# Exponent sums of a state-space scan formed inside a unit instead of between units

**Profiler page.** The page is one execution under the profiler, slowest core; times in us unless marked ns, Lnnn a source line. Parts: engine busy times, 40 slices in busy tenths (PEclk is TensorE's granted clock), DMA queues, the critical chain, the costliest instruction groups (busy, mean ns, idle before and its releaser), DMA issues.

```text
span 1735.3 us, 22489 instructions
## 1 busy us (share of the span) xinstructions
PE 1653.0 (95%) x7552; PEld 1363.9 (79%) x7552; DVE 1357.8 (78%) x1506; ACT 1153.6 (66%) x1321; POOL 49.8 (3%) x59
## 2 busy tenths in 40 slices
PE   6869999999999998999999999999999999999986
PEld 6758788877888876888888888888888888888865
DVE  4775445446697865898998998998989989989975
ACT  4465344445576544787877887787777777877864
POOL 0200000000002600000000000000000000000000
PEclk8979999999999987999999999999999999999998
DMA  8314555543645126699999999999999999999961
GB/s 291 112 70 155 172 173 185 182 165 113 218 146 206 49 97 231 240 372 331 356 377 323 373 369 327 369 363 338 369 355 337 375 338 352 371 348 350 374 252 37
DMA packets 230720, 458.15 MB, mean 264 GB/s; under 512 B 9216, under 2 KB 9728, under 8 KB 230528
## 3 DMA queue, kind: packets, MB, share of 16 engines
q1 hardware_dynamic: 228688, 451.33, 72.4%
q0 software_dynamic: 1008, 4.19, 0.7%
q10 hardware_dynamic: 960, 1.82, 0.3%
HBM read 456.26 MB, written 1.05 MB: 264 GB/s over the span
## 4 chain that ended last, share of the span: by engine, by line
PE 89%; DVE 5%; ACT 4%; issue 1%; DMA 1%; DVEq 0%; SPq 0%; ACTq 0%
PE ps L1695 27%; PE ps L1697 27%; PE ps L1696 27%; PE ps L1903 2%; PE ps L2124 1%; DVE wlo L1077 1%; PE ps L1677 1%; DMA raw<-in_e_w_in_dram 1%; PE ps L2142 0%; PE ps L2143 0%; PE ps L2052 0%; DVE aT_lo L1324 0%; DVE cv L1420 0%; ACT aT_hi L777 0%; ACT whi L596 0%
## 5 line engine op out<-in xcount | busy, mean ns | idle before, releaser
L1603 DVE TENSOR_TENSOR wlo<-raw,whi 128x1024 fp32r<-128x1024 f32 x666 | 790.5, 1222 | 87.4 <-ACT whi L983 68.2
L983 ACT ACTIVATE whi<-raw 128x1024 fp32r<-128x1024 f32 x666 | 692.3, 1058 | 134.0 <-PE ps L1697 133.3
L1695 PE MATMUL ps<-whi,xT_hi 128*128 128x512 f32 (+2 forms) x1248 | 493.3, 395 | 10.7 <-DVE xT_lo L1288 2.8
L1696 PE MATMUL ps<-wlo,xT_hi 128*128 128x512 f32 (+2 forms) x1248 | 489.3, 392 | 0.0
L1697 PE MATMUL ps<-whi,xT_lo 128*128 128x512 f32 (+2 forms) x1248 | 489.3, 392 | 0.0
L1077 DVE TENSOR_TENSOR wlo<-raw,whi 128x1024 fp32r<-128x1024 f32 (+2 forms) x192 | 227.5, 1204 | 176.9 <-ACT whi L596 175.9
L596 ACT ACTIVATE whi<-raw 128x1024 fp32r<-128x1024 f32 (+2 forms) x192 | 194.5, 1026 | 205.7 <-PE ps L1697 194.0
L1695 PEld LDWEIGHTS ps<-whi,xT_hi 128*128 128x128 f32 x1248 | 240.8, 193 | 61.0 <-DVE xT_lo L1288 3.0
L1697 PEld LDWEIGHTS ps<-whi,xT_lo 128*128 128x128 f32 x1248 | 240.4, 193 | 49.3
L1696 PEld LDWEIGHTS ps<-wlo,xT_hi 128*128 128x128 f32 x1248 | 240.6, 193 | 46.9
L1695 PE MATMUL ps<-whi,aT_hi 128*128 128x512 f32 x560 | 226.5, 404 | 7.2 <-DVE aT_lo L1324 7.2
(11 more groups left out here) (332 smaller groups left out, 1229.0 us busy)
## 6 DMA issues: line engine op xcount, KB each, us to landing
raw<-in_o_exp_wd_dram SPq DMA_DIRECT2D x112, 1024.0 KB, 7.1
raw<-in_o_exp_wg_dram SPq DMA_DIRECT2D x111, 1024.0 KB, 7.0
raw<-in_o_exp_wu_dram SPq DMA_DIRECT2D x110, 1024.0 KB, 6.9
raw<-in_o_w_in_dram SPq DMA_DIRECT2D x20, 1024.0 KB, 5.2
raw<-in_e_ffn_wg_dram SPq DMA_DIRECT2D x14, 1024.0 KB, 5.0
raw<-in_e_ffn_wu_dram SPq DMA_DIRECT2D x14, 1024.0 KB, 5.0
raw<-in_e_ffn_wd_dram SPq DMA_DIRECT2D x14, 1024.0 KB, 4.9
raw<-in_e_w_in_dram SPq DMA_DIRECT2D x8, 1024.0 KB, 10.6
```

The source lines that it names most:

```text
L983: a.activation(whi[:, q % SPL, :, :], landing(s, e_is_first, i, n)[:, k:k + HK, :], ACT.Copy).then_inc(s.hi_done, 1)
L1603: v.tensor_tensor(wlo[:, q % SPL, :, :], landing(s, peeled, i, i - base)[:, k:k + HK, :], whi[:, q % SPL, :, :], ALU.subtract).then_inc(s. ...
L1695: pe.matmul(out_ap, lh, rh, start=first, stop=False)
L1696: pe.matmul(out_ap, lh, rl, start=False, stop=False)
```

**Starting point.**

| | value |
|---|---|
| median of 3 runs | 1739.51 us (1739.27 to 1740.48) |
| profiled execution, its own time | 1737.1 us |
| its span in the profile | 1735.3 us |
| PE busy | 1653.0 us (95%) |
| PE weight loads busy | 1363.9 us (79%) |
| DVE busy | 1357.8 us (78%) |
| ACT busy | 1153.6 us (66%) |
| chain that ended last, by engine | PE 89%, DVE 5%, ACT 4% |

**Computes.**

```python
def step(state, inp):
    xc, ac, bc, cc = inp
    cum = jnp.cumsum(ac, axis=1)
    seg = cum[:, :, None] - cum[:, None, :]
    decay = jnp.exp(jnp.where(causal[None, :, :, None, None], seg, -jnp.inf))
    cb = jnp.einsum('btgn,bsgn->btsg', cc, bc)
    y_diag = jnp.einsum('btsg,btsgh,bsghp->btghp', cb, decay, xc)
    y_off = jnp.einsum('btgn,bghpn,btgh->btghp', cc, state, jnp.exp(cum))
    tail = jnp.exp(cum[:, -1:] - cum)
    new_state = state * jnp.exp(cum[:, -1])[..., None, None] + jnp.einsum('bsgn,bsgh,bsghp->bghpn', bc, tail, xc)
    return new_state, y_diag + y_off
```

**Patch.** In each unit that has exponents to form, TensorE forms them behind the unit's state product and ahead of the wait for the masked decays, instead of behind the unit's last product. The same instructions run with the same operands.

```diff
@@ -2046,6 +2046,8 @@
                 else:
                     pe.wait_ge(bk_sb, 5)
                 pe.matmul(ps[:, 7, 0:UW], Btok[:, g, :], xtl[:, i % 2, :], start=True, stop=True).then_inc(st_ps, 1)
+                if i + 2 < UNITS:
+                    spread_sums(i + 2)
                 pe.wait_ge(m_done, i + 1)
                 for j in range(HPU):
                     for c in range(NT):
@@ -2061,8 +2063,6 @@
                 if i == 2:
                     chunk("z3")
                 ssd(i)
-                if i + 2 < UNITS:
-                    spread_sums(i + 2)
             def turn_y(ns):
                 for n in ns:
                     g, t = n // 2, n % 2
```

**Outcome.** The kernel needs nearly the same time, 0.37% more.

The changed kernel takes 1745.51 us (median of 6 runs, 1739.73 to 1747.29) against 1739.07 us for the kernel before (6 runs), a ratio of 1.0037 with a 95% interval from 1.0019 to 1.0055: slower by 3.3 to 9.6 us. The profiled execution of the changed kernel took 1745.35 us, that of the kernel before 1737.1 us.

The account below looks back on a forecast made before the run. The prediction took TensorE to bound the scan and the chain after it. Five units at 1.57 us more (7.85 us), less 1.92 us given back, made +5.9 us: 1745.5 us, range 1742.8 to 1751.5.

Parts of the forecast that it names:

- The stage and its limit: Scan of about 560 to 607 us: the chain after it hangs on TensorE, so its gain or loss reaches the end.
- The cost of a unit: Units 0, 2, 3, 4 and 5: moved sums no longer fill the read-out's hole, 1.57 us more each, 7.85 us.
- Unit 1 is free: Unit 1 of the scan: the z3 projection follows it and needs no read-out, so it adds nothing.
- What is given back: Waits saved: ScalarE's state copy, 0.55 us (unit 0), 0.69 (unit 4); exponentials no longer behind sums, 0.68 (unit 6); 1.92 in all.
- The clock: Units 2 to 5: TensorE idles about 1.7 us in each 5.8 us, yet its clock was expected to hold.
- What a fall costs: Units 2 to 5: a clock fall to 1.2 GHz would cost some 4 us for each unit it catches.
- The sum: Whole kernel: 7.85 us lost less 1.92 us given back, +5.9 us; slower by over 0.2% given chance 0.84.
- Slack for the other engines: VectorE and ScalarE get slack that may shorten the tail by a microsecond or so.
- The other side: Products with the decays wait at each unit for masks or state copy; sums fill this: about 1737.5 us; faster, chance 0.03.

**Why the prediction was right in its sum, and where a step missed.**

The scan of layer 1 runs in eight units. The main cause of the measured slowdown, 1745.51 against 1739.07 us (ratio 1.0037, 1.0019 to 1.0055): VectorE's read-out of a unit's result banks, for which the next unit's state product waits, used to be covered by the exponent sums, some 1.5 us, behind the unit's last product. With the sums behind the state product, TensorE's weight loads stand idle for 1.70 us ahead of it. With the state product sent to another bank and the wait for the read-out moved behind it and the sums, the new order took 1736.63 us against 1737.87 us before (ratio 0.9996, 0.9987 to 1.0005): the loss was gone. The old order with the same edit took 1736.57 us, so the edit is no gain of its own.

- **The stage and its limit.** The prediction said that all behind the scan hangs on TensorE, so what the scan loses reaches the end. Right: from the read-out of unit 6 to the end both traces take 1132.0 us.
- **The cost of a unit.** The prediction took 1.57 us, the length of the sums, for each of units 0, 2, 3, 4 and 5. The mechanism was right and the size a little high: units 2 and 3 grew by 1.40 and 1.39 us at a full clock (4.34 to 5.74 us and 4.22 to 5.61 us). The stretch from the last product to the next state product is set by the read-out and kept its length (in unit 3, 2.00 us before, 2.01 us after). The stretch ahead of it, from the state product to the last product, grew by 1.38 us (2.22 to 3.60 us). In it the weight loads behind the sums begin 1.49 us after the first load of the sums (588.99 to 590.48 us); the 1.57 us of the prediction run to the end of the last load instead. The loads of the 16 products with the decays took 1.79 us from their start to the next load, against 1.89 us before.
- **Unit 1 is free.** Right: from its state product through the z3 projection it took 14.83 us before and 14.84 us after, as the projection needs no read-out.
- **What is given back.** The prediction counted 0.55, 0.69 and 0.68 us for the waits for ScalarE's copy of the state at units 0, 4 and 6. All three are gone. Unit 6 became 0.76 us shorter (4.98 to 4.22 us), and unit 0 grew by only 0.65 us. In unit 0 the sums had not covered the read-out to its end in the kernel before: the next state product stood 0.23 us behind them. The profile puts this wait down to GpSimd, but that product's own input from GpSimd was long there, and its load at 566.97 us followed the end of VectorE's read (566.17 + 0.69 = 566.86 us) by the same 0.11 us as elsewhere.
- **The clock.** Here a step failed. The prediction expected it to hold, since it had held with TensorE busy 2.79 of 4.10 us. In the profiled execution it fell to 0.50 (1.2 GHz) within units 4 and 5, after units 2 and 3 had been busy for 4.44 of 5.74 us and 4.28 of 5.61 us, and both took 7.2 us instead of 5.6: 3.15 us in all. One shorter stretch that had held was no evidence for four units in a row with such an idle time in each. The kernel before showed a counter-example right behind that stretch: unit 7, which no sums precede, already had the open read-out of 1.70 us, and the clock fell to 0.50 behind it:

```profile
604.54 0.30 PEld L2048 LDWEIGHTS ps<-xtl,Btok 128*128 128x128 f32 x2 [1.70 <-issue]
```

Windows behind it (length, TensorE busy, granted clock, DMA share, GB/s):

```profile
605.00:607.00 2.00, 2.00 (x19) 0.92 0.00 0
607.00:609.00 2.00, 1.92 (x7) 0.50 0.00 0
```

- **What a fall costs.** The prediction named some 4 us for each unit that a fall to 1.2 GHz catches. That was off too: it was 1.6 us a unit, since the clock came back within each. When unused matmuls filled the idle time ahead of the state products of units 3 to 6, the clock stayed at full there, the units took 5.54 to 5.56 us, and the kernel took 1742.35 us against 1737.87 us (1.0021, 1.0011 to 1.0031). In the trace of that run the scan was 4.44 us longer than before outside the one unit with a fall of the clock, and 1.53 us in that unit. So the open read-out by itself makes the kernel slower; the clock comes on top in some units. Why it falls behind one such unit and not behind another stays open. The Trainium skill says in "TensorE: Matmul & The Clock Gate", "What's actually happening", that TensorE's clock is gated by its own recent activity and that activity releases the throttle; the runs agree as far as they go, with 0.76 and 0.77 as the clock of units 4 and 5 with the idle time open and 1.00 with it filled, in one profiled execution of each.
- **The sum.** The prediction's +5.9 us (on 1739.51 us that is 1745.4, not 1745.5) stands beside +6.4 us of the medians, with an interval from 3.3 to 9.6 us. That it came so close is in part luck, as two errors have opposite signs: in the trace the open read-out less the given-back waits came to 4.7 us, not 5.9, and the clock, put at nothing, to 3.15 us in that execution.
- **Slack for the other engines.** The prediction allowed a microsecond for a shorter tail. None shows: behind the read-out of unit 6 both traces take 1132.0 us. But the same stretch took from 1130.4 to 1134.9 us in the five profiled kernels, so one trace of each could not show a microsecond.
- **The other side.** The prediction's way to a faster kernel was that waits for masks or for the state's copy at each unit would take the sums in. The masks were never waited for, and the copy at three units only, 1.92 us in all.

**What to carry to other kernels.**

Work that an in-order engine does between two dependent steps may be all that hides the answer of another engine. Before moving it, read off the hole from the last product to the release of the next one (here 1.70 us, which the kernel before already showed at the one unit that had no sums to cover it) and ask what will fill it in the new place. What made the two orders cost the same here was a buffer of its own for the product that waits, so that the wait moves behind the work. A hole that returns in every iteration can have a second price in the clock: look at the granted clock unit by unit, not only at the mean over the kernel, which was 0.97 after as well as before.

**What the runs showed of the hardware.**

- Idle times of 1.3 us for the matmuls (1.70 us for the weight loads), once in each 5.6 us, stood ahead of falls of the clock from full to 0.50, though TensorE was busy 4.44 of 5.74 us and 4.28 of 5.61 us in the two units ahead. Not always: in the changed kernel it held through units 0 to 3 and fell in units 4 and 5; with fillers at units 3 to 6 alone it fell behind unit 0; in the kernel before it fell in unit 7, within 605 to 607 us. At the lower level two weight loads of the sums took 0.76 us (602.50 us, changed kernel) instead of 0.42 us.
- Keeping TensorE busy in a wait with matmuls that nobody reads cost no time here: a unit took 5.54 us so, and 5.61 us with the wait idle. The weight load behind the wait began 0.05 us after VectorE's read had ended (602.53 us), and 0.11 us after it where TensorE was idle (594.17 us).
- In bank 7 the state product lies beside the columns that VectorE reads, and the wait for that read stood ahead of it; the two kernels without that wait write it to bank 0. The Trainium skill says in "PSUM — Partial Sum Buffer", "PSUM bank collisions raise a hardware error", that TensorE may not write a bank while another engine reads it in the same partitions, even at other bytes. No run here shows such a collision.
